# Layer 1's projection, convolution, gates and scans as one interleaved stage instead of three stages in a row

## What was changed

`input_projection` and `recurrence` are replaced by one function with one block and no barrier inside. TensorE takes 8 x chunks, 4 gate blocks and 8 z chunks in a fixed order, all through the two PSUM halves. The other engines follow the same order with fixed pieces of the gate and scan work behind each unit. The squares move from GpSimd to ScalarE; GpSimd multiplies seven chunks by silu(z). The two scans of a chunk become one over 1088 elements, in place, and the raw weight tile has one buffer (a second one only for the first load). The loops are unrolled. Cut to its core (the wait helpers, loads, `conv` and `softplus_rate` as before but unrolled):

```diff
+    ORDER = [x_(0), x_(1), x_(2), x_(3), g_(0), x_(4), x_(5), g_(1), x_(6), x_(7), g_(2), z_(0), z_(1), g_(3)] + [z_(j) for j in range(2, KC)]
+    SPLIT_X = {x_(2): 0, x_(4): 1, x_(6): 2, z_(0): 3}
+    ROOTS = {x_(4): 0, x_(6): 1, z_(0): 2, z_(2): 3}
+    region = lambda s: bank[:, 4 * (s % 2):4 * (s % 2) + 4, :]
...
+            @block.gpsimd
...
+                for c in range(KC - 1):
+                    pool.wait_ge(scan_own, block_over(c // 2))
+                    pool.wait_ge(slot_out, SLOT[z_(c)] + 1)
+                    pool.tensor_tensor(u_T[:, c, :], u_T[:, c, :], u_T[:, KC + c, :], ALU.mult).then_inc(gated, 1)
...
+            @block.scalar
...
+                def high(n):
+                    act.wait_ge(conv_own, CONV_OPS * (2 * n + 2))
+                    if n:
+                        act.wait_ge(slot_done, SLOT[g_(n - 1)] + 4)
+                    for c in range(2):
+                        act.activation(xc_hi[:, c, :], u_T[:, 2 * n + c, :], ACT.Copy).then_inc(xc_hi_d, 1)
+                    act.wait_ge(gw_in[n % 2], 32 * (n // 2 + 1))
+                    act.activation(gw_hi[:], gw_raw(n), ACT.Copy).then_inc(gw_hi_d, 1)
...
+                def powers(n):
...
+                        act.activation(a_t[:, c, :], r_t[:, c, :], ACT.Exp, scale=rate[:, ch:ch + 1]).then_inc(a_d, 1)
+                        act.activation(r_t[:, c, :], r_t[:, c, :], ACT.Tanh, scale=rate[:, ch:ch + 1]).then_inc(th_d, 1)
+                        act.wait_ge(a_d, ch + 1)
+                        act.wait_ge(ix_d, ch + 1)
+                        act.activation(s_t[:, c, :], a_t[:, c, :], ACT.Square).then_inc(sq_d, 1)
...
+                for unit in ORDER:
+                    if unit[0] == "g":
+                        sigmoids(unit[1])
+                        powers(unit[1])
+                        continue
+                    evacuate(unit)
+                    if weights_of(unit) + 2 < 2 * KC:
+                        split(weights_of(unit) + 2)
+                    if unit in SPLIT_X:
+                        high(SPLIT_X[unit])
+                    if unit in ROOTS:
+                        roots(ROOTS[unit])
...
+            @block.vector
...
+                def recur(n):
+                    two, base = slice(2 * n, 2 * n + 2), scan.n
+                    for c in range(2):
+                        dve.wait_ge(sqrt_d, 2 * n + c + 1)
+                        scan.done(dve.tensor_tensor(u_T[:, 2 * n + c, :], u_T[:, 2 * n + c, :], r_t[:, c, :], ALU.mult))
...
+                    for c in range(2):
+                        h = u_T[:, 2 * n + c, :]
+                        scan.done(dve.tensor_tensor_scan(h, a_t[:, c, :], h, 0.0, ALU.mult, ALU.add))
...
+                for unit in ORDER:
+                    kind, n = unit
+                    if kind == "g":
+                        inputs(n)
+                        expm1(n)
+                        continue
+                    if weights_of(unit) + 2 < 2 * KC:
+                        split(weights_of(unit) + 2)
+                    if unit == x_(2):
+                        conv(2)
+                        low(0)
+                        continue
+                    if unit in SPLIT_X:
+                        low(SPLIT_X[unit])
+                    if kind == "x":
+                        conv(n)
+                    if unit in ROOTS:
+                        recur(ROOTS[unit])
+                dve.wait_ge(slot_out, SLOT[z_(7)] + 1)
+                dve.tensor_tensor(u_T[:, 7, :], u_T[:, 7, :], u_T[:, 15, :], ALU.mult).then_inc(gated, 1)
...
+            @block.tensor
...
+                def gates(n):
+                    pe.wait_ge(gw_lo_d, n + 1)
+                    pe.wait_ge(xc_lo_d, 2 * n + 2)
+                    for m in range(2):
+                        for g in range(2):
+                            s = SLOT[g_(n)] + 2 * m + g
+                            pe.wait_ge(slot_out, s - 1)
...
+                for unit in ORDER[2:]:
+                    if unit[0] == "g":
+                        gates(unit[1])
+                        continue
+                    pe.wait_ge(w_lo_d, weights_of(unit) + 1)
+                    pe.wait_ge(slot_out, SLOT[unit] - 1)
...
+                    for kc in range(KC):
+                        feature_block(unit, kc)
...
-            input_projection(nc, bank, io, k, "in1", 1, io["r_w_in"][0], u_T[:, 0:KC, :], u_T, 2 * KC, KC, 0, branch)
-            part_over()
-            recurrence(nc, bank, io, k, u_T, branch, outs)
-            part_over()
+        recurrent_layer(nc, bank, io, k, u_T, outs)
+        part_over()
```

More of the change, by code:

```diff
@@ L642, in _ @@
                         feature_block(i, kc)
[L645 to L788, removed]
-                split(1, 1, 0, False)
-                if branch:
-                    softplus_rate(dve, Chain(dve, dve_rate), feat, t8, branch["rate"], act_rate, branch["rate_done"])
-                    dve.wait_ge(hist_sb, 1)
-                def conv(ch, c):
-                    own = Chain(dve, conv_own, ch * CONV_OPS)
-                    x = u_T[:, ds(ch, 1), :].rearrange("p o t -> p (o t)")
-                    out = xc[:, c, :]
-                    out_s = out[:, NP:T].rearrange("p (b t) -> p b t", t=NTOK)
-                    tap = lambda w: feat[:, ds(ch + (F_CW + 8 * w), 1)]
-                    dve.wait_ge(u_out, ch + 1)
-                    own.done(dve.tensor_copy(pad[:, :, 0:CW - 1], hist[:, ds(ch, 1), 0:24].rearrange("p o (b w) -> p (o b) w", w=CW - 1)))
-                    own.done(dve.tensor_copy(pad[:, :, CW - 1:], x[:, NP:T].rearrange("p (b t) -> p b t", t=NTOK)))
-                    own.done(dve.tensor_scalar(out, x, tap(CW - 1), feat[:, ds(ch + F_CB, 1)], ALU.mult, ALU.add))
-                    for w in range(CW - 1):
-                        n = CW - 1 - w
-                        own.wait()
-                        own.done(dve.scalar_tensor_tensor(out[:, n:NP], x[:, 0:NP - n], tap(w), out[:, n:NP], ALU.mult, ALU.add))
-                        own.done(dve.scalar_tensor_tensor(out_s, pad[:, :, w:w + NTOK], tap(w), out_s, ALU.mult, ALU.add))
-                    own.done(dve.tensor_copy(last[:, ds(ch, 1), 0:3].rearrange("p o w -> p (o w)"), x[:, NP - 3:NP]))
-                    own.done(dve.tensor_copy(last[:, ds(ch, 1), 3:27].rearrange("p o (b w) -> p (o b) w", w=3), pad[:, :, NTOK:NTOK + 3]))
-                    own.wait()
-                    assert own.n == CONV_OPS
[L815 to L820, removed]
-                        if branch and first == 1:
-                            dve.wait_ge(xc_kept, i * 2)
-                if n_m % 2:
-                    split(n_m - 1, 0, n_m // 2)
-            @block.tensor
-            def _(pe):
-                if branch:
-                    pe.wait_ge(hist_in, 32)
-                    for c in range(KC):
-                        mm = pe.transpose(bank[:, 7, 32 * c:32 * c + 32], hist_rows[:, P * c:P * c + P], k["ident"][0:32, 0:32])
-                    mm.then_inc(hist_ps, 1)
-                def one(m, b, half, first=False):
-                    if branch and first and m == 1:
-                        pe.wait_ge(hist_sb, 1)
-                    pe.wait_ge(w_hi_done, m + 1)
-                    pe.wait_ge(w_lo_done, m + 1)
-                    if not first:
-                        pe.wait_ge(u_out, m - 1)
-                    for kc in range(KC):
-                        if first and m == 0:
-                            pe.wait_ge(lo_done, kc + 1)
-                        for q in range(4):
-                            rows = slice(TQ * q, TQ * q + TQ)
-                            mm = split_matmul(pe, bank[:, 4 * b + q, 0:TQ], w_hi[:, b, kc, :], w_lo[:, b, kc, :],
-                                              x_hi[:, kc, rows], x_lo[:, kc, rows], kc == 0, kc == KC - 1)
-                    mm.then_inc(u_done, 1)
-                for_chunks(pe, lambda m, b, half: one(m, b, half, True), one)
@@ new lines, in recurrent_layer, with _, load, load_gates @@
+def recurrent_layer(nc, bank, io, k, u_T, outs):
+    NBLK, CONV_OPS, SCAN_OPS = KC // 2, 11, 9
+    x_, z_, g_ = (lambda n: ("x", n)), (lambda n: ("z", n)), (lambda n: ("g", n))
+    ORDER = [x_(0), x_(1), x_(2), x_(3), g_(0), x_(4), x_(5), g_(1), x_(6), x_(7), g_(2), z_(0), z_(1), g_(3)] + [z_(j) for j in range(2, KC)]
+    SPLIT_X = {x_(2): 0, x_(4): 1, x_(6): 2, z_(0): 3}
+    ROOTS = {x_(4): 0, x_(6): 1, z_(0): 2, z_(2): 3}
+    SLOT, count = {}, 0
+    for unit in ORDER:
+        SLOT[unit] = count
+        count += 4 if unit[0] == "g" else 1
+    of_weights = lambda i: x_(i) if i < KC else z_(i - KC)
+    weights_of = lambda unit: unit[1] + (KC if unit[0] == "z" else 0)
+    region = lambda s: bank[:, 4 * (s % 2):4 * (s % 2) + 4, :]
+    xn_T, feat = u_T[:, 0:KC, :], k["feat"]
+    with ExitStack() as ctx:
+        sb = lambda n, shape, dt=F32: ctx.enter_context(nc.sbuf_tensor(f"lru_{n}", shape, dt))
+        sem = lambda n: k["semaphore"](f"lru_{n}")
```

(277 more changed lines are left out.)

169 lines of the change are left out of this document (removed).

## What the kernel has to compute

```python
xb, z = jnp.split(h @ w_in, 2, axis=-1)                # (T,1024) @ (1024,2048)
xpad = jnp.concatenate([conv_buf, xb], axis=1)
new_conv = xpad[:, -(CONV_W - 1):]
xc = conv_b + sum(xpad[:, k:k + T] * conv_w[k] for k in range(4))
xr = xc.reshape(B, T, 4, 256)
r = sigmoid(einsum('btnw,nwv->btnv', xr, w_a) + b_a)   # 4 blocks of 256 x 256
i = sigmoid(einsum('btnw,nwv->btnv', xr, w_x) + b_x)
log_a = -8 * r * softplus(-lam)
a = exp(log_a)
b = sqrt(-expm1(2 * log_a)) * (i * xc)
h_t = a_t * h_(t-1) + b_t                              # scan over time
return (h * silu(z)) @ w_o, new_conv, h_last
```

## Where the time went without the edit

| what | before |
|---|---|
| time, median of 3 runs | 1596.99 us |
| profiled execution: its span | 1597.9 us |
| TensorE matmul busy | 1395.8 us, 87% |
| VectorE busy | 732.8 us, 46% |
| ScalarE busy | 510.6 us, 32% |
| GpSimd busy | 195.3 us, 12% |
| first of layer 1's projection matmuls to the last, about | 1136 to 1336 us |
| gate products, about | 1343 to 1399 us |
| gate elementwise work and scans, about | 1399 to 1477 us |

### One profiled run, no edit

One profiled execution on the slowest core, in us unless ns is written; L12 is line 12 of the kernel. 1 busy time (PEld: TensorE's weight loads), 2 busy tenths in 40 slices (PEclk: granted clock), 3 DMA queues, 4 the chain that ended last, 5 costly groups with the idle time before them and its releaser, 6 DMA issues. The chain is left out here.

```text
span 1597.9 us, 25602 instructions
## 1 busy us (share of the span) xinstructions
PE 1395.8 (87%) x10572; PEld 1119.0 (70%) x10572; DVE 732.8 (46%) x1009; ACT 510.6 (32%) x736; POOL 195.3 (12%) x166
## 2 busy tenths in 40 slices
PE   4799999799998999979999999899599998900997
PEld 2698899687887878735555555587599997900685
DVE  2514132054262534477888783421665202388432
ACT  4321221134242433412222221433422323561422
POOL 0400000000000000022333220021100000063121
PEclk8799999899999999979999999899799998955999
DMA  9444610110010122276878760642211101000431
GB/s 313 148 156 133 214 43 16 33 34 0 26 33 26 33 77 88 52 292 259 286 298 317 307 256 29 209 132 86 63 53 39 39 26 53 0 0 5 170 105 66
DMA packets 102807, 180.51 MB, mean 113 GB/s; under 512 B 14757, under 2 KB 68907, under 8 KB 94538
## 3 DMA queue, kind: packets, MB, share of 16 engines
q1 hardware_dynamic: 88906, 95.50, 19.1%
q0 software_dynamic: 13824, 83.89, 13.7%
HBM read 162.10 MB, written 14.65 MB: 111 GB/s over the span
## 5 line engine op out<-in xcount | busy, mean ns | idle before, releaser
L79 PE MATMUL bank<-in_x_hi,in_w_hi 128*128 128x272 f32 x992 | 293.4, 296 | 12.1 <-DVE in_x_lo L788 6.8
L81 PE MATMUL bank<-in_x_hi,in_w_lo 128*128 128x272 f32 x992 | 290.6, 293 | 0.0
L80 PE MATMUL bank<-in_x_lo,in_w_hi 128*128 128x272 f32 x992 | 289.3, 292 | 0.0
L79 PEld LDWEIGHTS bank<-in_x_hi,in_w_hi 128*128 128x128 f32 x992 | 190.5, 192 | 20.1 <-issue 14.3
L80 PEld LDWEIGHTS bank<-in_x_lo,in_w_hi 128*128 128x128 f32 x992 | 190.8, 192 | 0.1
L81 PEld LDWEIGHTS bank<-in_x_hi,in_w_lo 128*128 128x128 f32 x992 | 190.2, 192 | 0.0
L1464 PE MATMUL bank<-u_T,q_rows 32*64 32x512 f32 x2560 | 146.1, 606 | 0.0
L79 PE MATMUL bank<-out_w_hi,out_g_hi 128*128 128x512 f32 (+1 forms) x288 | 115.3, 400 | 10.6 <-DVE out_w_lo L1705 10.5
L1093 PE MATMUL bank<-u_T,arena 128*128 128x272 f32 (+1 forms) x512 | 120.5, 396 | 3.1 <-DVE q_lo L1020 3.1
L1093 PEld LDWEIGHTS bank<-u_T,arena 128*128 128x128 f32 x512 | 98.4, 194 | 23.3 <-DVE q_lo L1020 4.8
L81 PE MATMUL bank<-out_w_hi,out_g_lo 128*128 128x512 f32 (+1 forms) x288 | 114.0, 396 | 0.0
(11 more groups left out here) (273 smaller groups left out, 2346.1 us busy)
## 6 DMA issues: line engine op xcount, KB each, us to landing
u_T<-in_w_ada SPq DMA_DIRECT2D x12, 2048.0 KB, 9.1
in_w_raw<-in_r_w_in SPq DMA_DIRECT2D x16, 512.0 KB, 3.9
in_w_raw<-in_a_w_in SPq DMA_DIRECT2D x15, 512.0 KB, 4.1
x_tiles<-in_x_prompt SPq DMA_DIRECT2D x8, 512.0 KB, 11.4
g_mid<-u_T SPq DMA_DIRECT2D x4, 1024.0 KB, 4.0
out_w_raw<-in_a_w_o SPq DMA_DIRECT2D x8, 512.0 KB, 6.2
u_T<-g_mid SPq DMA_DIRECT2D x8, 512.0 KB, 5.9
out_x_in<-in_x_prompt SPq DMA_DIRECT2D x8, 512.0 KB, 4.7
```

What stands on the lines that cost most here:

```text
L79: pe.matmul(out, w_hi, x_hi, start=start, stop=False)
L80: pe.matmul(out, w_hi, x_lo, start=False, stop=False)
L81: return pe.matmul(out, w_lo, x_hi, start=False, stop=stop)
```

## On the chip

Change in run time: -5.4%.

The kernel takes 1511.74 us (median of 4 runs, 1509.52 to 1513.99) against 1597.47 us of the kernel before (median of 4): a ratio of 0.9456, with a 95% interval of 0.9438 to 0.9474. That is 85.7 us less, inside the forecast range of 1504 to 1536 and 4 us under the number.

A forecast was written before the change was run, and what follows sets the result against it. TensorE's matmuls were taken to bound layer 1 up to its output projection: 238.5 us plus 8 head, 7 stalls and 6 tail gives 259.5 against 341, saving about 81 us. Forecast 1516 us, range 1504 to 1536.

The forecast's parts named there:

- TensorE's matmul time sets the end: Layer 1 up to its output projection: 1536 projection and 384 gate matmuls at full clock, 238.5 us, exceed VectorE's 173 us.
- the stretch: Layer 1 up to its output projection, 341 us in the kernel before, from 1136 to 1477 us; forecast 259.5 us.
- the 78 us of elementwise work and scans: Before the output projection in the kernel before: TensorE idle at half clock, VectorE busy 67 us and setting the end.
- the 7 us of barrier and splitting: Layer 1 before its output projection: 7 us of barrier and weight splitting, counted as stage structure beyond matmul time.
- the gaps in the gate products: Gaps between TensorE's matmuls within the 56 us of gate products in the kernel before, counted as stage structure.
- the size of the stalls: TensorE waiting a few microseconds ahead of gate blocks, because VectorE's work is uneven; 7 us in all.
- a middle block: Two x chunks and a gate block in TensorE's order: 36 us of TensorE, about 38 us of VectorE.
- The tail: End of layer 1's work before the output projection: last copy-out, one multiply and barrier, 6 us.
- The head over pure matmul time: Start of layer 1's work before the output projection: 8 us added to the 238.5 us of matmuls.
- The forecast way to a slower result: In-order VectorE and ScalarE queues expose four gate blocks' chains, costing 140 us: about 1656 us; slower by over 0.3%, chance 0.03.
- the smaller parts: Moved squares and the single scan in the gate and scan work: matter only through VectorE's and ScalarE's load; no size given.

## Review

### Why the prediction was right, and where it was off

The main cause, shown by runs: projection matmuls that do not depend on the gates now stand beside the gate and scan work, in which TensorE used to idle. With the same one-stage kernel, no barrier inside, but the four gate blocks put behind all projection matmuls, the time was 1580.1 us: 68 of the 85.7 us were back. With the gate blocks put together between the x and the z chunks it was 1556.4 us, 45 us over the kernel after. What else changed, the lost barriers and the moved work, stays in both of these kernels; with the gate blocks last it leaves 17 us of gain.

- The forecast was that TensorE's matmul time sets the end: 1920 matmuls of 0.124 us, 238.5 us, where the stretch had taken 341. That held: from the first to the last of them it is busy 245.0 of 245.7 us.
- It named as what goes the 78 us of elementwise work and scans, the 7 us of barrier and splitting and the gaps in the gate products. That held too. The time between the last matmul and the output projection fell from 79.2 us to 3.4. The rest came from the 7.8 us at the barrier ahead of the gate products and from about 5.5 us of gaps and lower clock among the matmuls (251.1 us for them before, without that wait, 245.7 after): 75.8 + 7.8 + 5.5 = 89.1 us in this stretch, and the rest of the kernel gives back about 2 of it in the profiled executions.
- The step that missed is the size of the stalls: 7 us were put down because a middle block was held to need 38 us of VectorE against 36 us of TensorE. Measured: VectorE is busy 29.8 us of a middle block of 36.2, and TensorE waits for a gate block once, for 0.6 us. Two of the durations in the 38 were means of the old last stage, where GpSimd ran beside VectorE: expm1 2.0 us and the scan 3.0 for 1024 elements, or 3.2 for 1088. Undisturbed they take 1.29 and 2.37 us for 1088. With two of each in a block that accounts for 3.1 of the 8.2 us between 38 and 29.8. The other 5 lie in the convolutions, splits and small operations, which the forecast did not price one by one, so what was wrong in them stays open. The stretched operations alone would not have brought a stall: with the squares put back on GpSimd, expm1 had a mean of 1.99 us again, VectorE was busy 31.4 us of a middle block, and the time was 1510.7 us, the same.
- The tail was put at 6 us and is 3.4. The head over pure matmul time was put at 8 us and is about 9.4: the forecast counted from 1136 us, 2.8 us ahead of the first projection matmul, and from there to the last matmul it is 2.8 + 245.7 us, less 238.5 of matmuls and 0.6 of stalls. Together with the stalls that is 13.4 us instead of 21. Of these 7.6 us the rest of the kernel gave back about 2 in the profiled executions, and the time came 4 us under the number, well inside the range.
- The forecast way to a slower result was that each block's chain runs without overlap, at some 35 us of idle per block and at half clock. The kernel with the gate blocks last shows what such a chain costs here: 14 us of wait ahead of each of three gate blocks and 26 us behind the last, and a mean granted clock of 0.68 to 0.75 over a wait and its gate block. That is 68 us where 140 were put down, so it was priced at about twice its cost here; and in the changed kernel it does not occur.
- That the smaller parts matter only through load was right: in the three-stage kernel, squares on ScalarE and one scan per chunk in place brought 8 us (1590.4 against 1598.7).

What stays open is how the other 17 us divide between the lost barriers, the finer blocks (two chunks instead of four) and the moved operations. The trace puts 7.8 us on the barrier and weight split ahead of the gate products; no run took one barrier away alone. Open too is how much of the 45 us the chunks between the gate blocks must cover: with the gate blocks together, 7.7 us of each 14 us wait are ScalarE's powers, which stand ahead of the next block's split in its queue, and the other order was not run.

The Trainium skill, page "SBUF — State Buffer", section "🔬 SBUF: two separate sides", says that a GpSimd operation and a VectorE operation with two inputs in SBUF contend for one shared pair of ports, which is an exclusive lock: whichever starts first holds it for its whole instruction, and the other waits. The trace agrees: a weight split of 1.22 us that began inside a GpSimd multiply ended 1.07 us after that multiply did and so showed 2.77 us.

### What to carry to other kernels

Where a stage leaves TensorE idle beside a chain of elementwise work, look for matmuls elsewhere that do not depend on it, and put them both between the chain's blocks and behind the last one: the two places were worth about 45 and 24 us here, the first with each block's split queued behind the powers of the block before it. Price the other engines from undisturbed single operations, block by block; with 30 of 36 us busy the slack took even the stretched operations. Taking work off an engine inside the old stage brought a tenth of it.

### What the runs showed of the hardware

A GpSimd multiply of two 128x1088 fp32 tiles and a VectorE operation on two tiles do not share time but take turns: with four of each started together, four expm1 took 11.7 us and four multiplies 13.9, where the first alone take 1.3 and the second 2.5 each; four multiplies and three expm1 in turn would be 14.0. So a group's mean duration can hold another engine's time: the mean of 3.0 us for a scan of 1024 elements in the old stage is made of five scans of 2.26 to 2.27 us and three that began while a GpSimd operation ran and took 4.04 to 4.51. With TensorE idle for 14 us ahead of each gate block, the mean granted clock of wait and block together was 0.68 to 0.75, between its two levels of 1.2 GHz (0.50) and 2.4 GHz; in the unbroken stretch it was 0.99.
